# Rows of w_out scaled one in ten steps over four heads, and other steps for the next head's units

**Profiler page.** One profiled execution on the slowest core, in us unless ns is written; L12 is line 12 of the kernel. 1 busy time (PEld: TensorE's weight loads), 2 busy tenths in 40 slices (PEclk: granted clock), 3 DMA queues, 4 the chain that ended last, 5 costly groups with the idle time before them and its releaser, 6 DMA issues.

```text
span 2644.4 us, 50147 instructions; the slowest of 8 cores (2625.4 to 2644.4 us)
## 1 busy us (share of the span) xinstructions
PE 2390.9 (90%) x14176; PEld 1244.4 (47%) x14440; DVE 1583.8 (60%) x3128; ACT 1495.5 (57%) x2966; POOL 1007.9 (38%) x1366
## 2 busy tenths in 40 slices
PE   2788888669989999999999899889997999999998
PEld 2534444335555554444454444445554554444444
DVE  1668774436663366557484799747775337474754
ACT  3566665548884354436272777679987336352432
POOL 4445555221114543335353355621111553333333
PEclk9899999879999999999999999999999999999999
DMA  9675657566423245536343222142212217353441
GB/s 215 132 147 109 131 105 152 164 154 108 109 74 120 65 139 171 155 102 193 97 134 112 73 58 76 42 141 66 66 50 96 105 49 229 93 158 98 125 128 48
DMA packets 115848, 303.37 MB, mean 115 GB/s; under 512 B 13584, under 2 KB 32336, under 8 KB 113728
## 3 DMA queue, kind: packets, MB, share of 16 engines
q1 hardware_dynamic: 98864, 253.95, 30.3%
q0 software_dynamic: 16720, 46.21, 11.9%
HBM read 308.23 MB, written 54.87 MB: 137 GB/s over the span
## 4 chain that ended last, share of the span: by engine, by line
PE 68%; DMA 9%; issue 7%; DVE 6%; ACT 6%; POOL 3%; SPq 1%; DVEq 0%; ACTq 0%; POOLq 0%; another core or an unknown queue 0%
PE ps L114 61%; PE ps L117 4%; PE ps L121 4%; DMA wof<-w_out 3%; DVE accv L139 2%; DMA xt<-x 2%; DMA wx<-scr_wx 2%; ACT agv L124 1%; DVE agv L139 1%; SPq L162 1%; POOL actT L127 1%; ACT junk L124 1%; ACT L124 1%; DMA wv<-w_v 1%; POOL wob L136 1%
## 5 line engine op out<-in xcount | busy, mean ns | idle before, releaser
L114 PE MATMUL ps<-hT,wup 128*128 128x512 bf16 x2759 | 612.6, 379 | 3.0
L139 DVE SCALAR_TENSOR_TENSOR agv<-ps,pfm_sb,agv 128x511 f32<-128x511 f32 x704 | 481.8, 743 | 53.7 <-ACT agv L124 38.9
L114 PEld LDWEIGHTS ps<-hT,wup 128*128 128x128 bf16 x2816 | 275.5, 98 | 327.8
L124 ACT ACTIVATE agv<-ps,pfm_sb 128x512 f32<-128x512 f32 x352 | 266.3, 777 | 259.9 <-POOL actT L127 166.0
L124 ACT ACTIVATE PT<-ps 128x512 bf16<-128x512 f32 (+3 forms) x640 | 318.8, 537 | 95.4 <-PE ps L114 78.7
L127 POOL TENSOR_TENSOR actT<-agv 128x512 bf16<-128x512 f32 x176 | 224.3, 1274 | 369.9 <-ACT agv L124 338.2
L114 PE MATMUL ps<-wdn,actT 128*128 128x512 bf16 x1377 | 307.2, 379 | 3.1 <-POOL actT L127 1.4
L127 DVE TENSOR_TENSOR tb<-ps,gate_bc 128x512 f32<-128x512 f32 x128 | 88.5, 691 | 336.7 <-PE ps L114 336.7
L127 POOL TENSOR_TENSOR x<-x,tb 128x512 f32<-128x512 f32 x128 | 162.7, 1271 | 328.4 <-DVE tb L127 306.6
L117 PE MATMUL ps<-vtok,PT 128*128 128x129 bf16 x2176 | 233.7, 225 | 55.2 <-POOL PT L158 42.5
L114 PE MATMUL ps<-hT,wqk 128*128 128x512 bf16 x999 | 263.2, 392 | 12.3 <-DVE kT L139 5.0
(11 more groups left out here) (181 smaller groups left out, 3608.2 us busy)
## 6 DMA issues: line engine op xcount, KB each, us to landing
wup<-scr_wup SPq DMA_DIRECT2D x176, 512.0 KB, 3.7
mk<-scr_mask SPq DMA_DIRECT2D x96, 256.0 KB, 3.9
x<-x SPq DMA_DIRECT2D x48, 512.0 KB, 4.3
wx<-scr_wx SPq DMA_DIRECT2D x82, 256.0 KB, 3.0
y<-x SPq DMA_DIRECT2D x32, 512.0 KB, 5.3
scr_wup<-w_up POOLq DMA_DIRECT2D x22, 512.0 KB, 8.3
wdn<-scr_wdown SPq DMA_DIRECT2D x22, 512.0 KB, 5.0
scr_v<-vst SPq DMA_DIRECT2D x64, 132.0 KB, 1.8
```

Source lines behind the costliest of these rows:

```text
L114: return NO_INST if self.h is None else self.h.matmul(out, lhsT=lhsT, rhs=rhs, start=start, stop=stop)
L124: return NO_INST if self.h is None else self.h.activation(out=out, in_=in_, func=func, **kw)
L139: return NO_INST if self.h is None else self.h.scalar_tensor_tensor(out=out, in0=in0, scalar=scalar, in1=in1, op0=op0, op1=op1)
```

**Timings so far.**

| | us |
|---|---|
| median of 3 runs | 2639.64 (2639.27 to 2646.36) |
| the profiled execution: its time | 2646.0 |
| its span, slowest core | 2644.4 |
| spans of the 8 cores | 2625.4 to 2644.4 |
| mean granted clock of the cores | 0.970 to 0.976 |
| TensorE matmul busy | 2390.9 (90%) |
| VectorE busy | 1583.8 (60%) |
| ScalarE busy | 1495.5 (57%) |
| GpSimd busy | 1007.9 (38%) |

**Reference program.**

```python
q = rms_norm(q.reshape(bsz, seq, 8, 128), q_norm_g)     # seq = 2048
k = rms_norm(k.reshape(bsz, seq, 8, 128), k_norm_g)
y_attn = moba_attention(q, k, v)     # own causal block + top-3 past blocks of 256 keys
y_attn = rms_norm(y_attn, attn_norm_g)
...
y_ssm = rms_norm(y.reshape(bsz, seq, 2, 512), ssm_norm_g.reshape(2, 512))
return jnp.concatenate([y_attn, y_ssm], axis=-1) @ w_out     # w_out: 2048 x 1024
```

**Patch.** The unit "ws" comes at steps 3, 13, 23 and 33 of heads 0 to 3, where it came at steps 3, 8, ..., 38 of heads 0 and 1. The four lists that place the units of the next head have other numbers, for all heads and both sequences. The work is the same.

```diff
-QA = [(0, 0), (2, 6), (8, 10), (15, 16), (20, 21), (25, 26), (28, 29), (32, 35)]
-QL = [3, 8, 13, 19, 24, 28, 31, 37]
-QN = [4, 10, 15, 20, 25, 29, 32, 38]
-QD = [6, 13, 15, 22, 25, 29, 38, 42]
+QA = [(0, 0), (2, 6), (8, 10), (14, 17), (20, 20), (25, 25), (28, 29), (32, 34)]
+QL = [3, 8, 12, 19, 24, 27, 31, 36]
+QN = [4, 10, 13, 20, 25, 28, 32, 37]
+QD = [6, 11, 16, 23, 26, 29, 32, 40]
 G2, G3 = 42, 44
...
-            if b == 0 and h < 2 and k % 5 == 3:
-                yield ("ws", h * 8 + k // 5)
+            if b == 0 and h < 4 and k % 10 == 3:
+                yield ("ws", h * 4 + k // 10)
```

**After the run.** Run time went down by 0.78%.

| | before | after |
|---|---|---|
| median of 20 runs, us | 2643.76 | 2623.66 |
| ratio to the kernel before | | 0.9922 (95% interval 0.9907 to 0.9936) |
| profiled execution: its time, us | 2646.0 | 2617.77 |
| span, slowest core, us | 2644.4 | 2616.2 |
| matmul busy, us | 2390.9 (90%) | 2400.7 (92%) |

The change took 20 us off, 0.8%, where 38 us were forecast; 2623.66 us lies above the forecast range of 2591 to 2620 us. The ratios here compare only runs in which no die was held at a lower clock, so a ratio is not exactly the quotient of two medians.

The account below looks back on a forecast made before the run. The prediction took w_out loads to pace the first two heads, about 119 us against 74 unhindered, bounding the gain at 45. 45 - 5 - 2 = 38 us less gave 2602 us, range 2591 to 2620.

Parts of the forecast that it names:

- the term for heads 2 and 3: Heads two and three receive eight units beside the modulation's late units; 1 us each was taken for collisions.
- a unit in ten steps mostly hides its load: In later heads ten steps take 8.7 to 9.8 us, above the 5.8 us round and 7.3 us average between scalings.
- the first two heads are paced by the w_out loads: Heads 0 and 1 of sequence 0: loads, not matmuls, set the pace, 7.3 us a unit; about 119 us, unhindered 74.
- the first load and the mask behind it: Head 0: the first load (26.62 us) and the mask write and load behind it stay, losing 5 us as before.
- the moved projection units bring zero: All other heads, where TensorE is busy 57.2 of 60 us: counted as zero, with 5 us either way.
- the moved units bunch against the mask multiplies: Slower case: loads stay late in four heads, 50 us each, plus 0.5 us in 12 heads; about 2649 us; slower 0.02.

**Why the direction was right and the size half of the forecast.**

The main cause of the measured outcome has two sides. First, spreading the w_out units over four heads brought the gain: TensorE's waits for GpSimd's causal selects, which stood behind the w_out loads, fell from 42.0 to 0.6 us on core 0. With the next head's units at their new steps and the w_out units left where they were, the kernel took 2643.87 us against 2647.25 on the same chip (ratio 0.9993, interval 0.9977 to 1.001), so without the moved w_out units the 0.8% are not there. Second, about as much again was lost to a wait that the forecast did not price. SyncE takes its list in order, and the unit at step 3 stands ahead of the block mask's store at step 4. Where the unit is late, the mask is late. With SyncE alone taking the mask first the kernel took 2600.9 us, ratio 0.9838 (0.9819 to 0.9857), against a ratio of 0.9922 for the change as made.

The step of the forecast that failed is the term for heads 2 and 3: 1 us each for collisions, with the reason that a unit in ten steps mostly hides its load. The forecast looked at the load and not at what stands behind the unit in SyncE's list. By its terms the four heads would take about 159 us: 79 for the first two, 80 for the others. They took 183.4, and 161.3 with the mask taken first on SyncE alone. So this one order is 22 of the 24 us that were missing in these heads.

Point by point:

- That the first two heads are paced by the w_out loads, at 7.3 us a unit, was borne out in the main; their waits for the masks, told below, are a part of it. They took 52.3 + 61.0 us before and 46.9 + 37.7 after, 28.7 us less. The forecast had 40 less (119 to 79).
- That the first load and the mask behind it cost 5 us of head 0 was mis-sized. The forecast gives that head about 40 us, and it takes 46.9. In the run with all w_out units two steps later, behind the mask store, it takes 41.2, so 5.7 us are the same order again: SyncE holds the mask behind the first unit.
- That ten steps take 8.7 to 9.8 us, more than a load's round of 5.8 to 7.3, so that a unit mostly hides its load, compared an average round with an average distance. The load for the first unit of heads 2 and 3 is issued at step 33 of the head before, right behind a 1 MB load of w_ada at step 32, and took 11.56 us for head 2 on core 0, more than the ten steps. But a late load alone is not what cost. In head 1 one w_out load took 11.04 us behind a w_ada load, GpSimd waited 5.9 us for it, and the head still took 36.5 us on that core. That unit is not the one ahead of the mask. With the mask first on SyncE GpSimd waited for w_out's loads as long as in the kernel before.
- The 1 us each for collisions in heads 2 and 3 was far too small. Head 3 went from 39.3 to 48.3 us. Head 2 stayed at 50, for another reason than before: its old 50.1 us came from the last old units, which ran until 587.1 us on core 0, 15 us into a head that began at 572.2, and the forecast counted that head as 39. With the modulation one head later head 2 fell to 37.9 us and head 3 stayed at 49.8, which ties the late load to w_ada's.
- That the moved projection units bring zero, with 5 us either way, was borne out. Twelve heads are 4.4 us shorter together (432.5 to 428.1).
- The sum of these is 28.7 - 9.4 + 4.4 = 23.7 us from the traces, 20.1 us between the medians. The rest was not traced; single executions differ by more than that: on average over the cores head 0 starts at 447.6 us in one profile and at 439.3 in the other, ahead of anything that the change touches.
- The forecast of 2602 us also started from 2639.64 us, the median of three runs, where twenty gave 2643.76. That is 4 of the 22 us between forecast and result.

The forecast named the right danger, "the moved units bunch against the mask multiplies", but as a way to a slower kernel at 50 us in each of four heads, and gave it 2 in 100. It came true in part: three of four heads were held, for one pause each, of 7.8, 12.0 and 7.8 us on core 0.

The sign stood in the trace before. The forecast read that TensorE waited for GpSimd's selects. VectorE stood 25.4 us for the mask loads in the same two heads, behind the same units, and the forecast counted of this only the mask behind the first load, in its 5 us for head 0. How the old loss in those two heads divides between selects and masks was not tested.

The waits also misled by their totals. GpSimd stood 85.9 us for w_out's loads before, 43.7 after, and 86.5 with the mask taken first on SyncE, which is 43 us faster than the kernel before by the ratio. VectorE's wait for the mask loads is no better guide across all three: 25.4, 36.7 and 10.3 us. It tells only the last two apart. What does follow the time is the time that TensorE itself was not busy within those four heads, on core 0: 48.5, 35.8 and 13.7 us.

The Trainium skill, page "DMA: Bandwidth & Descriptors", section "Anatomy of one DMA — SWDGE (gpsimd) path", states that DMA engines do not wait on semaphores and that the wait takes place on the issuing sequencer before dispatch. The trace agrees on where the wait took place: SyncE held back the store of a mask that was ready at 519.5 us until 527.67, while it waited for the unit ahead. The same page, section "Issuing engines are not separate DMA queues", says that transfers started by different engines run on the same 16 DMA engines and interleave. The trace agrees: a w_out load issued by SyncE took 11.56 us behind a w_ada load issued by GpSimd, and 4.7 us without it.

**What to carry to other kernels.**

Before a background unit is spaced out, list what stands behind it in each in-order queue it passes through, the issuing engine's above all, and put it behind the latency-bound transfer of the stage, not ahead of it. Where something urgent must stand behind a unit, compare the unit's slowest load with the distance, not the mean, and look for the big transfer issued just before it. A wait's total says little by itself: with the same 86 us of waiting before the w_out scaling, the four heads took 202.7 us in one order and 161.3 in another.

**What the runs showed of the hardware.**

A load slows down behind one that another engine issued: a 512 KB load issued by SyncE took 4.7 us in the run with no 1 MB load from GpSimd ahead of it, and 11.6 us when issued 4.7 us behind such a load (a 512 KB load of GpSimd's followed 2.8 us behind it). On core 0 of the changed kernel the four w_out loads that were issued 2.5 to 5.6 us behind a w_ada load took 10.4 to 13.1 us.

The pause also shows in TensorE's granted clock. In head 2 on core 0 TensorE ended a matmul at 530.25 us and was idle for 12.0 us; the granted clock was 1.00 over 530 to 535 us, 0.52 over 535 to 541.6 and 0.50, the lower of its two levels (1.2 GHz), over 541.6 to 545, and 1.00 again over 550 to 564.6. Over the whole head it averaged 0.90, against 1.00 in head 1. This cost little: TensorE was busy 36.32 us for 324 matmuls in head 2 and 35.01 us for 324 in head 1, so that 1.3 us of the loss is longer busy time, and 13.5 us is idle time.
